# An expert loop with 160-row and 128-row blocks: rest rows as quarter strips, VectorE's order of work, and the order of the loads at the end

**Profiler page.** One profiled execution on the slowest core, in us unless ns is written; L12 is line 12 of the kernel. 1 busy time (PEld: TensorE's weight loads), 2 busy tenths in 40 slices (PEclk: granted clock), 3 DMA queues, 4 the chain that ended last, 5 costly groups with the idle time before them and its releaser, 6 DMA issues.

```text
span 1237.9 us, 22316 instructions
## 1 busy us (share of the span) xinstructions
PE 1183.2 (96%) x7154; PEld 1000.6 (81%) x7154; DVE 776.8 (63%) x1628; ACT 425.1 (34%) x582; POOL 613.7 (50%) x507
## 2 busy tenths in 40 slices
PE   6999999999999899999999999999999999999995
PEld 6897989847874499898889889888888888898842
DVE  6665657478998256566566566566566566656628
ACT  5253535263342032333333333233233233233313
POOL 5323222000656456566656656656656666666210
PEclk9999999999999999999999999999999999999998
DMA  9211111313353799999999999999999999999783
GB/s 357 74 35 52 34 51 35 143 64 143 103 171 106 285 320 353 362 374 358 364 369 358 364 369 356 361 367 351 359 365 350 359 347 349 364 343 354 223 280 157
DMA packets 85925, 325.96 MB, mean 263 GB/s; under 512 B 16149, under 2 KB 32610, under 8 KB 61058
## 3 DMA queue, kind: packets, MB, share of 16 engines
q1 hardware_dynamic: 57888, 253.70, 52.2%
q0 software_dynamic: 27696, 71.42, 23.1%
q10 hardware_dynamic: 306, 0.37, 0.1%
HBM read 278.61 MB, written 55.20 MB: 270 GB/s over the span
## 4 chain that ended last, share of the span: by engine, by line
PE 57%; DMA 18%; DVE 12%; issue 5%; ACT 4%; DVEq 1%; POOL 1%; SPq 1%; ACTq 0%; POOLq 0%
PE bank L981 26%; DMA wd_raw<-in_w_down 14%; PE bank L118 9%; PE bank L120 9%; PE bank L119 9%; PE bank L450 2%; PE bank L1008 2%; POOL expert_list L812 1%; DVE wd_lo L1380 1%; ACT wd_hi L1110 1%; DVEq L708 1%; DMA win_raw<-in_w_in 1%; DMA routed<-routed_rows 1%; DVE routed L1486 1%; DVE h L1169 1%
## 5 line engine op out<-in xcount | busy, mean ns | idle before, releaser
L981 PEld LDWEIGHTS bank<-xT,wgu 128*128 128x128 f32 x4096 | 512.2, 191 | 49.8 <-issue 29.3
L981 PE MATMUL bank<-xT,wgu 128*128 128x160 f32 (+1 forms) x4096 | 524.5, 289 | 12.4 <-DVE hid_lo L1372 9.0
L833 POOL DMA_INDIRECT xg<-h_rows,from_row x288 | 331.6, 1151 | 108.4 <-issue 83.6
L1380 DVE TENSOR_TENSOR wd_lo<-wd_raw,wd_hi 128x1024 fp32r<-128x1024 f32 x128 | 151.3, 1223 | 239.9 <-ACT wd_hi L1110 235.8
L1110 ACT ACTIVATE wd_hi<-wd_raw 128x1024 fp32r<-128x1024 f32 x128 | 128.3, 1049 | 344.0 <-DMA wd_raw<-in_w_down 344.0
L863 POOL DMA_INDIRECT routed_rows<-ysb,to_row x96 | 147.1, 1533 | 189.5 <-DVE ysb L1421 147.3
L812 POOL DMA_INDIRECT expert_list<-entry,place x64 | 64.7, 1010 | 127.6 <-DVE place L1230 110.0
L118 PE MATMUL bank<-hT_hi,win_hi 128*128 128x348 f32 (+1 forms) x320 | 113.6, 355 | 9.6 <-DVE hT_lo L548 9.6
L358 POOL TENSOR_TENSOR win_lo<-win_raw,win_hi 128x1024 fp32r<-128x1024 f32 x16 | 44.6, 2793 | 142.7 <-ACT win_hi L473 142.7
L119 PE MATMUL bank<-hT_lo,win_hi 128*128 128x348 f32 (+1 forms) x320 | 113.1, 353 | 0.0
L120 PE MATMUL bank<-hT_hi,win_lo 128*128 128x348 f32 (+1 forms) x320 | 112.8, 353 | 0.0
(11 more groups left out here) (219 smaller groups left out, 1471.1 us busy)
## 6 DMA issues: line engine op xcount, KB each, us to landing
wgu<-in_w_gu SPq DMA_DIRECT2D x128, 1024.0 KB, 18.9
wd_raw<-in_w_down SPq DMA_DIRECT2D x64, 1024.0 KB, 13.3
win_raw<-in_w_in SPq DMA_DIRECT2D x16, 512.0 KB, 3.8
routed<-routed_rows SPq DMA_DIRECT2D x16, 512.0 KB, 11.0
xg<-h_rows,from_row POOLq DMA_INDIRECT x288, 9.3
hT_raw<-in_hT SPq DMA_DIRECT2D x8, 520.0 KB, 7.8
routed_rows<-zeros POOLq DMA_DIRECT2D x1, 4096.0 KB, 17.1
wout_raw<-in_w_out SPq DMA_DIRECT2D x1, 4096.0 KB, 13.9
```

The costliest lines, as they stand in the source:

```text
L833: pool.indirect_dma_start(out=xg[b][:, g, :], out_offset=None, in_=h1_quarters, in_offset=bass.IndirectOffsetOnAxis(ap=from_row[b][:, g:g ...
L981: mm = pe.matmul(bank[:, 2 * f + half, 0:BLOCK[b]], wgu[j % WGU][:, f, k, c:c + P], xT[b][:, k, 0:BLOCK[b]], start=(k == 0), stop=(k == KT ...
L1380: dve.tensor_tensor(wd_lo[b][:, k, :], wd_raw[b][:, k, :], wd_hi[b][:, k, :].bitcast(F32), ALU.subtract).then_inc(wd_lo_ready, 1)
```

**Timings so far.**

- median of three runs: 1239.85 us (1237.76 to 1241.42)
- the profiled execution's own time, and its span: 1239.79 us, 1237.9 us
- PE busy: 1183.2 us (96%)
- DVE busy: 776.8 us (63%)
- ACT busy: 425.1 us (34%)
- POOL busy: 613.7 us (50%)
- granted TensorE clock, mean: 0.99 of full speed
- chain that ended last: PE 57%, DMA 18%, DVE 12%, issue 5%, ACT 4%
- w_gu loads (1 MB each): 128, median 18.9 us from issue to landing
- w_down loads (1 MB each): 64, median 13.3 us
- the expert loop: about 470 to 1170 us of the span

**Reference program.**

```python
def body(b, acc):                       # one block of rows of one expert
    gu = x_pad[rows] @ w_gu[e]          # 1024 -> 2 * 256
    y = ((silu(gu[:, :f]) * gu[:, f:]) @ w_down[e]) * rw[:, None]   # 256 -> 1024
    return acc.at[rows].add(y)

ffn = routed + shared
h = layer_norm(ALPHA * h + ffn, ln_gain[i, 1], ln_bias[i, 1])
```

**Modification.** The two halves of the rest's contraction are now accumulated in PSUM, with the 1024 output columns as four quarters of 256 in four strips of 32 partitions. ScalarE scales all four strips in one operation of 128 x 256, VectorE's two additions are gone, and GpSimd scatters 128 quarter rows of 1 KB instead of 32 rows of 4 KB. In each turn of the loop VectorE forms the first half of the gated product of block j+1 before it transposes the rows of block j+2, and no longer waits for the whole up-projection of block j+1 first. At the end, the shared expert's product for tile 0 and the first sum for tile 0 are moved forward on TensorE, and the loads of the two accumulators are interleaved.

```diff
-YS = tuple(3 if r else 1 for r in REST)
+YS = (1, 1)
+RESTS = tuple(2 if r else 0 for r in REST)
...
 def experts_pool(pool):
...
-            for half, r in enumerate((P, REST[b])[0:STORES[b]]):
+            pool.indirect_dma_start(
+                out=routed_rows[b],
+                out_offset=bass.IndirectOffsetOnAxis(ap=to_row[b][:, 0:1], axis=0),
+                in_=ysb[b][:, 0, :], in_offset=None,
+                bounds_check=SEQ - 1, oob_is_err=False, compute_op=ALU.add
+                ).then_inc(y_stored[b], 16)
+            if REST[b]:
+                pool.wait_ge(y_rest_ready, 2 * RESTS[0] + before(RESTS, i, j))
+                pool.sem_inc(pool_pass, 1)
                 pool.indirect_dma_start(
-                    out=routed_rows[b],
-                    out_offset=bass.IndirectOffsetOnAxis(ap=to_row[b][0:r, half:half + 1],
-                                                         axis=0),
-                    in_=ysb[b][0:r, half, :], in_offset=None,
-                    bounds_check=SEQ - 1, oob_is_err=False, compute_op=ALU.add
+                    out=routed_quarters,
+                    out_offset=bass.IndirectOffsetOnAxis(ap=to_row[b][:, 1:2], axis=0),
+                    in_=ysb[b][:, 1, 0:QD], in_offset=None,
+                    bounds_check=NQ * SEQ - 1, oob_is_err=False, compute_op=ALU.add
                     ).then_inc(y_stored[b], 16)
...
 def down(i, j):
...
             if REST[b]:
-                pe.wait_ge(y_dve, YS[1] + before(YS, i, j))
-            for c in range(2 if REST[b] else 0):
-                for k in range(FT):
-                    at = rest_at(c, k)
-                    mm = pe.matmul(bank[at:at + REST[b], 6 + c, :], hid_rest[:, k, :],
-                                   wd_raw[b][:, k, c * 512:(c + 1) * 512],
-                                   start=True, stop=True)
-                mm.then_inc(down_done, 1)
+                pe.wait_ge(y_rest_ready, RESTS[0] + before(RESTS, i, j))
+            for k in range(FT if REST[b] else 0):
+                for q in range(NQ):
+                    mm = pe.matmul(bank[q * SQ:(q + 1) * SQ, 6, 0:QD], hid_rest[:, k, :],
+                                   wd_raw[b][:, k, q * QD:(q + 1) * QD],
+                                   start=(k == 0), stop=(k == FT - 1))
+                    if k == FT - 1 and q % 2:
+                        mm.then_inc(down_done, 1)
...
 experts_pe, around the last blocks:
             down(i, j)
+            if more == 1:
+                pe.wait_ge(sdn_loaded, 16)
+                pe.wait_ge(hid_ready, (i + j) * FT + 2 * FT + 1)
+                pe.sem_inc(pe_pass, 1)
+                shared_down(pe, 0)
             if not more:
-                pe.wait_ge(sdn_loaded, 16)
-                for n in range(BY_BANK):
-                    if n == BY_BANK // 2:
-                        pe.wait_ge(y_act, i + j + 2)
-                        pe.sem_inc(pe_pass, 1)
-                        pe.wait_ge(y_dve, YS[1] + before(YS, i, j + 1))
-                        pe.sem_inc(pe_pass, 1)
-                    shared_down(pe, n)
+                shared_down(pe, 1)
+                pe.wait_ge(y_act, i + j + 2)
+                pe.sem_inc(pe_pass, 1)
+                pe.wait_ge(y_dve, i + j + 2)
+                pe.sem_inc(pe_pass, 1)
+                shared_down(pe, 2)
+                add_first_sum(pe, 0)
+                pe.wait_ge(y_rest_ready, RESTS[0] + before(RESTS, i, j))
+                pe.sem_inc(pe_pass, 1)
+                shared_down(pe, 3)
...
 experts_act:
-            for c in range(2 if REST[b] else 0):
-                act.wait_ge(down_done, done + 3 + c)
-                at, to = rest_at(c, 1), rest_at(c, 0)
-                act.activation(y_rest[to:to + REST[b], :], bank[at:at + REST[b], 6 + c, :],
-                               ACT.Copy, scale=of_row[b][at:at + REST[b], 1, 1:2]
-                               ).then_inc(y_rest_ready, 1)
+            if REST[b]:
+                act.wait_ge(down_done, done + 4)
+                act.activation(ysb[b][:, 1, 0:QD], bank[:, 6, 0:QD], ACT.Copy,
+                               scale=of_row[b][:, 1, 1:2]).then_inc(y_rest_ready, 2)
...
 experts_dve:
-            dve.tensor_copy(to_row[b][:, :], of_row[b][:, :, 0]).then_inc(of_ready, 1)
+            if REST[b]:
+                dve.tensor_scalar(to_row[b][:, 1:2], of_row[b][:, 1, 0:1], float(NQ),
+                                  quarter[:, 0:1], ALU.mult, ALU.add)
+            dve.tensor_copy(to_row[b][:, 0:1], of_row[b][:, 0, 0:1]).then_inc(of_ready, 1)
...
+        split_lo(0, 0)
         dve.wait_ge(lists_rest_loaded, 16 * NQ)
         dve.wait_ge(sched_loaded, 16)
-        split_lo(0, 0)
         for i, j, more in steps(dve):
             t, b = i + j, j % 2
+            if more:
+                dve.wait_ge(down_done, DOWNS[1] + before(DOWNS, i, j))
+                hidden(i, j + 1, 0)
             if more >= 2:
-                dve.wait_ge(up_done, t * UPS + 2 * UPS)
                 turn(i, j + 2)
             if more >= 4:
                 rows_from(i, j + 4)
             if more:
-                dve.wait_ge(down_done, DOWNS[1] + before(DOWNS, i, j))
-                hidden(i, j + 1, 0)
                 hidden(i, j + 1, 1)
                 split_lo(i, j + 1)
...
-            for c in range(2 if REST[b] else 0):
-                dve.wait_ge(y_rest_ready, before([2 * (r > 0) for r in REST], i, j) + c + 1)
-                at = rest_at(c, 0)
-                dve.scalar_tensor_tensor(
-                    ysb[b][0:REST[b], 1, c * 512:(c + 1) * 512],
-                    bank[at:at + REST[b], 6 + c, :],
-                    of_row[b][at:at + REST[b], 1, 1:2], y_rest[at:at + REST[b], :],
-                    ALU.mult, ALU.add).then_inc(y_dve, 1)
...
 last_sp:
-        for b in range(2):
-            sp.wait_ge(stores_done, b + 1)
-            for j in range(TILES):
-                sp.dma_start(routed[b][:, j, :], routed_rows[b][cols(j), :]
-                             ).then_inc(routed_ready[b][j], 16)
+        def load_sum(b, j):
+            sp.dma_start(routed[b][:, j, :], routed_rows[b][cols(j), :]
+                         ).then_inc(routed_ready[b][j], 16)
+
+        sp.wait_ge(stores_done, 1)
+        for j in range(BY_BANK):
+            load_sum(0, j)
+        sp.wait_ge(stores_done, 2)
+        load_sum(1, 0)
+        for j in range(BY_BANK, TILES):
+            load_sum(1, j - BY_BANK + 1)
+            load_sum(0, j)
+        for j in range(TILES - BY_BANK + 1, TILES):
+            load_sum(1, j)
...
 last_pe:
-        for n in range(BY_BANK):
+        for n in range(1, BY_BANK):
             add_first_sum(pe, n)
```

More of the change, by code:

```diff
@@ L133, in build @@
     routed_rows = [nc.dram_tensor(f"routed_rows{b}", (SEQ, D), F32).ap() for b in range(2)]
+    routed_quarters = routed_rows[0].rearrange("t (q f) -> (t q) f", q=NQ)
     sched_dram = nc.dram_tensor("sched_dram", (P, 4), I32).ap()
@@ L227, in build @@
     sg = m.at("sg", 40960, [P, FT, SEQ], F32)
-    y_rest = m.at("y_rest", 49152, [P, 512], F32)
     sh = m.at("sh", 57504, [P, FT, SEQ], F32)
@@ L645, in build @@
     halves = lambda a: a.rearrange("p (c t) -> p c t", c=2)
-    def rest_at(c, k):
-        return (2 * c + k) * SQ
     def before(counts, i, j):
@@ L1326, in experts_dve @@
         for done_sem, count in ((up_done, UPS), (down_done, DOWNS[1]),
-                                (y_act, 1), (y_dve, YS[1]), (hid_ready, FT)):
+                                (y_act, 1), (y_dve, YS[1]), (hid_ready, FT),
+                                (y_rest_ready, RESTS[0])):
             dve.sem_inc(done_sem, count)
```

**Effect.** Run time went down by 0.72%.

| | before | after |
|---|---|---|
| median, same chip (6 runs each) | 1239.09 us | 1231.01 us (1230.54 to 1231.57) |
| ratio, 95% interval | | 0.9928 (0.9914 to 0.9941) |
| span of the profiled execution | 1237.9 us | 1229.0 us |
| DVE, ACT busy | 776.8, 425.1 us | 733.1, 390.0 us |
| DMA packets | 85,925 | 88,998 |

The kernel became 8.1 us faster. The last three rows divide the 8.9 us between the two spans: 2.0 us were won ahead of the last even block, 6.9 us between it and the first sum, nothing after.

What follows compares the result with a forecast made beforehand. The prediction took TensorE as close to its limit in the loop, with the DMA engines at a share of 1.02. It summed 1239.85 - 6 (loop) - 5 (tail) = 1228.9, rounded to 1229 us, range 1216 to 1239.

Steps and rivals of the forecast that it cites:

- The loop: Expert loop: 8 us from a TensorE wait removed, 2 us given back for transfers, 6 us net.
- The tail: After the expert loop: the second accumulator's first load stands behind four 512 KB loads instead of eight; 5 us counted.
- The eight normalizations: Kernel end, after VectorE's first sum: at 3.9 us each they set the pace and stay unchanged.
- this wait should go: Expert loop: the up-projection's 9.0 us wait for hid_lo goes through VectorE's new order and dropped additions; 8 us counted.
- The allowance for the transfers: Expert loop: same bytes in shorter time need about 365 GB/s, and quarter strips add small packets; 2 us given back.
- the way to the other side: Expert loop: transfers set the pace, TensorE's wait only moves, more packets cost time; ends at 1248 us; slower given 0.07.
- four times as many rest packets: Expert loop, part of the case for a slower kernel: they cost 0.4 us per pair, 13 us over 32 pairs.
- The rest matmuls: Expert loop, TensorE: they keep their column count, so no gain or loss was counted.

**Why the time fell by 8 us and not by 11.**

The main cause of the gain is the order of the loads at the end: put alone into the kernel before, it took the time from 1239.46 to 1233.91 us, 5.5 us; taken out of the changed kernel, it cost 5.8 us. The loop, for which the prediction counted 6 us, gave 1.6 us, and by another way than foreseen. That the measured 1231.01 us lie only 2 us from the forecast of 1229 us is partly luck: 4.4 us were missing in the loop, but about 1.5 us came that no term had foreseen, and the kernel before measured 0.8 us less than the 1239.85 us that the sum started from.

**The tail, forecast at 5 us.** The step was: the first load of the second accumulator stands behind four loads of 512 KB and no longer behind eight, 2 MB less. The size was right, with 5.5 us alone, and so was the cause, the order. One part went otherwise: in the changed kernel the second accumulator's load starts only when the last scatter has landed, and the four loads ahead of it run beside that scatter. So it takes 3.61 us, where with the old order put back it took 7.71 us. The eight normalizations behind it keep their pace as forecast: 36.0 us before and 36.1 us after, from the first sum to the end.

**The loop, forecast at 8 us less 2.** The step that failed is "this wait should go. I count 8 us". The up-projection's wait for the product's low part (hid_lo) did go, from 9.0 us to none. But it was no cost of its own. In the middle of the loop a pair of blocks moves about 8.4 MB (360 GB/s times 23.43 us), and over stretches of 180 and 200 us the transfers of either kernel reach no more than 364 GB/s there. TensorE has to wait for this somewhere, and the profile names whatever stands last between the late down weights and the matmul. Before, that was the gated product; after, ScalarE's scaling (from 0.8 to 13.9 us); with the scaling moved ahead as well, the split of the weights (15.0 us), at 1232.63 us and with the down weights landing after 15.8 in place of 13.1 us. A pair took 23.48 us before and 23.43 us after. With 1 MB of up weights less per pair the changed kernel took 1211.88 us and the kernel before 1216.35 us, TensorE was busy without a gap in both, and the kernel before, with its old order, kept 22.56 us per pair. So 0.9 us per pair belongs to the transfers, and none of it to VectorE's order.

**The allowance for the transfers, forecast at 2 us,** is the term that was mis-sized: with 1.6 us won in the loop, it had to be about 6.4 of the 8. The prediction named this as the way to the other side: "TensorE's wait only moves to the down weights". That half came true. The DMA share of 1.02 that it had read could not decide it: with 1 MB less per pair the share was still 1.00, and TensorE never waited. The other half, four times as many rest packets at 0.4 us per pair, a price that no run shows, did not come: there are 3,073 packets more, and the pair isn't longer. The Trainium skill, "Perfetto Trace Analysis", section "DMA Optimizations", says that small transfers under 2 KB carry a considerable overhead; for these strips of 1 KB in place of rows of 4 KB no cost shows in the 23.48 and 23.43 us.

**The rest matmuls,** forecast at the same cost: 1.00 us for 16 instructions against 0.99 us for 8. Right.

**Which part did what.** Forming the first half of the product ahead of the transposition is worth nothing here: with VectorE's old order put back into the changed kernel it took 1230.99 us against 1231.01 us, and the wait for hid_lo did not return. It was the quarter strips, which take the additions off VectorE, that cleared that wait. What the change gives beyond the load order is 2.9 us (1233.91 to 1231.01 us). About 1.6 us of it lie in the loop: from the first to the last even block's rest matmuls, the profiled executions of two kernels without the strips take 721.15 and 721.06 us, and those of three with them 719.45, 719.50 and 719.62 us (720.77 us with the strips and the scaling moved ahead of the split). One of the three has VectorE's old order, so this part is the strips'; how they shorten a loop whose pace the transfers set is not shown. The remaining 1.3 us are not traced to a place. TensorE's moved work at the end was not run alone. In the profiled executions, the stretch from the last even block's rest matmuls to the end is no shorter with it: 58.1 us in the changed kernel, 57.8 us in the kernel before with the new load order alone.

The 6.9 us that the two profiles show ahead of the first sum are more than the order is worth. In the kernel before, that stretch took 29.0 us in an execution in which TensorE also stood still for 2.6 us and its clock fell; with the old load order and no fall of the clock there it took 26.9 us (the kernel before with 1 MB less per pair) and 26.3 us (the changed kernel with the old order), with the new order 21.8 to 22.3 us.

**What to carry to other kernels.**

A DMA share of 1 over a long stretch does not tell by itself whether the transfers set the pace, and the matrix engine's waits do not either. Look at the pace per unit of work first: two kernels with the same pace there probably have the same limit, whatever their waits are called. A wait named in the profile is only worth its microseconds if nothing behind it arrives just as late; loading half a megabyte less per block, as a trial, told here in one run which it was. At the end of a kernel, put the first pair of operands that the last engine needs near the front of the queue: here that was worth 5.5 us, and all rearrangement of the loop 1.6 us.

**What the runs showed of the hardware.**

The loop, which mixes 1 MB weight loads with gathers of 1 KB rows and scatters that add, stays at 354 to 365 GB/s over stretches of 180 and 200 us between 520 and 1100 us, with its DMA engines at a share of 1.02 or 1.03; with 1 MB less per pair the share stays at 1.00 to 1.02 at 319 to 331 GB/s. In the tail the plain loads of 512 KB ran at 397 to 430 GB/s in most slices of a microsecond. The Trainium skill, "DMA: Bandwidth & Descriptors", section "Bandwidth", has 425 GB/s for a load of 16 MB by a core that streams alone, and about 358 GB/s as a core's share when both cores of a pair stream. The tail agrees with the first; the loop, on one core, sits at the second, and no run here shows whether it is the memory or the mixture that holds it there.

The end of the kernel before also shows the granted clock fall behind a gap: in its profiled execution TensorE stood still for 2.6 us ahead of the last down-projection, of whose twelve matmuls the second to the sixth took 0.43 us each and those from the eighth on 0.23 us; in the changed kernel, with the shared expert's product for tile 0 in that gap, all but the last (0.25 us) took 0.23 us. A shorter gap at the same place did not do it: in the kernel before with the new load order alone TensorE stood still for 1.45 us, and all twelve but the first took 0.23 us. The mean granted clock from 1160 to 1200 us was 0.96 of full speed before and 1.00 in the other two, that is, some of the stretch at 1.2 GHz in the first and all of it at 2.4 GHz in the others.
